# Summing the adaLN gate by feature block in the merge loop, with transposes in place of selection products

## The edit

Each of the four column groups now sums 256 features of its own over all inputs, so a gate unit holds 256 of the inputs for 1024 features, and a block of 1024 features takes four iterations. Both gate units of an iteration stand in a row after the fourth product unit. After a block, ScalarE copies TR once and TensorE turns it with two transposes, after the fifth product unit; VectorE adds bias and multiplies for eight feature tiles at once. The host arranges the gate's weights accordingly. TensorE's merge loop is written out in Python instead of a hardware loop, and ScalarE and VectorE have two loops with one iteration written out behind each. The number of gate matmuls and the loads stay.

```diff
+            def gate_unit(v, w):
+                for kk in range(2):
+                    for j in range(4):
+                        at = AW * (4 * kk + j)
+                        mm = pe.matmul(TR[32 * j:32 * j + 32, 0:AW], cpad[:, 2 * v + kk, :], w[:, at:at + AW],
+                                       start=(v == 0 and kk == 0), stop=(v == 7 and kk == 1), tile_position=(0, 32 * j))
+                return mm
...
-                    if c in (1, 3):
-                        s = (c - 1) // 2
-                        pe.wait_ge(gate_loaded[s], 16 * it + 16)
-                        if s == 0 and not first:
-                            pe.wait_ge(gpart_ready, it)
-                        ada_unit(TR, gate_ring[:, s, :], s).then_inc(gate_used, 1)
-                    if c == 5:
-                        pe.wait_ge(gpart_ready, it + 1)
-                        if not first:
-                            pe.wait_ge(gbias_ready, it)
-                        select(SC, 0).then_inc(gsel_done, 1)
-
-            merge(0, first=True)
-            with pe.Fori(1, 8) as it:
+                    if c == 3:
+                        if block == 1 and at == 0:
+                            pe.wait_ge(gpart_ready, 1)
+                        for s in range(2):
+                            pe.wait_ge(gate_loaded[s], 16 * it + 16)
+                            gate_unit(2 * at + s, gate_ring[:, s, :]).then_inc(gate_used, 1)
+                    if c == 4 and at == 3:
+                        pe.wait_ge(gpart_ready, block + 1)
+                        if block == 1:
+                            pe.wait_ge(gbias_ready, 1)
+                        for t in range(2):
+                            mm = pe.transpose(SC[:, 128 * t:128 * t + 128], part[:, 0, 128 * t:128 * t + 128], ident[:, :])
+                        mm.then_inc(gsel_done, 1)
+
+            for it in range(8):
                 merge(it)
...
-                    if c == 4:
-                        act.wait_ge(gate_used, 2 * it + 2)
+                    if c == 3 and block is not None:
+                        act.wait_ge(gate_used, 8 * block + 8)
                         act.activation(part[:, 0, :], TR[:, 0:AW], ACT.Copy).then_inc(gpart_ready, 1)
```

More of the change, by code:

```diff
@@ L583, in _, with merge @@
             pe.wait_ge(yaf_ready, 8)
-            def merge(it, first=False):
+            def merge(it):
                 a = 12 + it
+                block, at = divmod(it, 4)
                 for c in range(6):
@@ L635, in _ @@
             sum_squares(sig_b, True)
-            pe.wait_ge(gate_ready, 8)
+            pe.wait_ge(gate_ready, 2)
             pe.wait_ge(out_gated, 2 * KT - 2)
@@ L853, in merge_hi, with merge @@
                 act.activation(m_hi[:, bass.ds(n, 1), :], m_f[:, :].unsqueeze(1), ACT.Copy).then_inc(mhi_ready, 1)
-            def merge(it, first=False):
+            def merge(it, first=False, block=None):
                 a = 12 + it
@@ L871, in merge @@
                     split(a, c + 3, after_ya=True)
-                    if c == 4:
-                        act.wait_ge(gate_used, 2 * it + 2)
+                    if c == 3 and block is not None:
+                        act.wait_ge(gate_used, 8 * block + 8)
                         act.activation(part[:, 0, :], TR[:, 0:AW], ACT.Copy).then_inc(gpart_ready, 1)
             merge(0, first=True)
-            with act.Fori(1, 8) as it:
+            with act.Fori(1, 3) as it:
                 merge(it)
+            merge(3, block=0)
+            with act.Fori(4, 7) as it:
+                merge(it)
+            merge(7, block=1)
             merge_hi(KT - 1)
@@ L1232, in merge @@
                         merge_lo(2 * it + c // 3 - 1)
[L1233 to L1240, removed]
+                if block is None:
+                    return
+                dve.wait_ge(gsel_done, block + 1)
+                tiles = slice(8 * block, 8 * block + 8)
+                got = SC[:, 0:256].rearrange("p (t j r) -> p j t r", t=2, j=4)[:, :, :, 0:NC]
+                to = gate_g[:, tiles, :].rearrange("p (j t) n -> p j t n", t=2)
+                bias = vecs[:, V_ADAB + 32 + 8 * block:V_ADAB + 40 + 8 * block].rearrange("p (j t) -> p j t", t=2)
+                post = vecs[:, V_GPOST + 8 * block:V_GPOST + 8 * block + 8].unsqueeze(2).to_broadcast([128, 8, NC])
+                dve.tensor_tensor(to, got, bias.unsqueeze(3).to_broadcast([128, 4, 2, NC]), ALU.add).then_inc(gbias_ready, 1)
+                dve.wait_ge(gbias_ready, block + 1)
+                dve.tensor_tensor(gate_g[:, tiles, :], gate_g[:, tiles, :], post, ALU.mult).then_inc(gate_ready, 1)
             merge(0, first=True)
-            with dve.Fori(1, 8) as it:
+            with dve.Fori(1, 3) as it:
                 merge(it)
+            merge(3, block=0)
+            with dve.Fori(4, 7) as it:
+                merge(it)
+            merge(7, block=1)
             merge_lo(KT - 1)
@@ L1265, in out_tile @@
                 split(a, c + 2, after_ya=True)
-            dve.wait_ge(gate_ready, 8)
+            dve.wait_ge(gate_ready, 2)
             out_tile(20, 0, 0, first=True)
@@ L1357 @@
     ada0 = np.stack([u for p in range(8) for c in (D_MODEL + AW * p, AW * p) for u in ada_units(c)])
-    ada1 = np.stack([u for p in range(8) for u in ada_units(2 * D_MODEL + AW * p)])
+    ada1 = aw[:, 2 * D_MODEL:].reshape(8, 2, 128, 2, 4 * AW).transpose(3, 0, 2, 1, 4).reshape(16, 128, UNIT)
     head, trig, ident, sel, cnt = constants()
```

## The program it belongs to

```python
mod = silu(c) @ ada_w + ada_b                 # (9, 2048) @ (2048, 6144)
shift, scale, gate = split(mod, 3, axis=-1)
h = rmsnorm(x, g_pre) * (1 + scale[:, None]) + shift[:, None]
...
gates = sigmoid(h @ w_merge + b_merge)
g_a, g_b = split(gates, 2, axis=-1)
out = rmsnorm((g_a * ya + g_b * yb) @ w_out, g_post)
y = x + gate[:, None] * out
```

## Baseline

| | |
|---|---|
| measured, median of three | 974.0 us |
| profiled execution: its own time, its span | 972.49 us, 970.6 us |
| TensorE matmul busy | 931.2 us (96%) |
| VectorE, ScalarE busy | 519.1 us (53%), 419.9 us (43%) |
| granted TensorE clock, mean | 0.98 |
| merge stage, 656 to 689 us: TensorE, VectorE, ScalarE busy | 33.00, 14.65, 12.14 us of 33.00 |
| in the same stretch: granted clock, DMA share | 1.00, 0.64 |

### Its profile

The page is one execution under the profiler, slowest core; times in us unless marked ns, Lnnn a source line. Parts: engine busy times, 40 slices in busy tenths (PEclk is TensorE's granted clock), DMA queues, the critical chain, the costliest instruction groups (busy, mean ns, idle before and its releaser), DMA issues.

```text
span 970.6 us, 19247 instructions
## 1 busy us (share of the span) xinstructions
PE 931.2 (96%) x7854; PEld 880.3 (91%) x7854; DVE 519.1 (53%) x689; ACT 419.9 (43%) x527; POOL 54.8 (6%) x38
## 2 busy tenths in 40 slices
PE   4678999999999999999999999999999999999997
PEld 1346999999999999999999999999999999999997
DVE  5422476666766667667555334443444444446664
ACT  3211565465655555545334443333343343344330
POOL 0000001101010110103111000000000000000000
PEclk9687999999999999999999999999999999999999
DMA  9999668576585855865554566567476466545535
GB/s 374 419 377 421 269 245 290 184 296 224 179 306 173 319 196 205 302 232 179 186 191 180 177 267 251 180 254 256 138 281 237 169 259 223 209 150 184 187 131 179
DMA packets 40855, 229.97 MB, mean 237 GB/s; under 512 B 8816, under 2 KB 12272, under 8 KB 13936
## 3 DMA queue, kind: packets, MB, share of 16 engines
q1 hardware_dynamic: 40816, 229.39, 64.0%
HBM read 217.16 MB, written 12.22 MB: 236 GB/s over the span
## 4 chain that ended last, share of the span: by engine, by line
PE 86%; DMA 6%; DVE 5%; ACT 1%; issue 1%; SPq 0%; DVEq 0%; ACTq 0%
PE bank L383 26%; PE bank L384 26%; PE bank L385 25%; DMA ada_ring<-ada 5%; PE bank L366 3%; DVE s_t L1055 2%; DVE w_lo L961 2%; PE bank L572 1%; PE bank L509 1%; PE bank L375 1%; DMA sel<-sel_in 1%; PE bank L534 1%; DVE raw L1285 0%; PE bank L510 0%; PE bank L495 0%
## 5 line engine op out<-in xcount | busy, mean ns | idle before, releaser
L383 PE MATMUL bank<-h_hi,w_hi 128*128 128x264 f32 x1504 | 434.6, 289 | 3.1 <-DVE w_lo L961 2.5
L384 PE MATMUL bank<-h_lo,w_hi 128*128 128x264 f32 x1504 | 427.4, 284 | 0.0
L385 PE MATMUL bank<-h_hi,w_lo 128*128 128x264 f32 x1488 | 422.4, 284 | 0.0
L961 DVE TENSOR_TENSOR w_lo<-raw,w_hi 128x2048 fp32r<-128x2048 f32 x133 | 304.4, 2289 | 181.4 <-PE bank L385 179.4
L383 PEld LDWEIGHTS bank<-h_hi,w_hi 128*128 128x128 f32 x1504 | 284.5, 189 | 11.4 <-DVE w_lo L961 5.9
L384 PEld LDWEIGHTS bank<-h_lo,w_hi 128*128 128x128 f32 x1504 | 284.7, 189 | 0.3
L385 PEld LDWEIGHTS bank<-h_hi,w_lo 128*128 128x128 f32 x1488 | 280.2, 188 | 0.0
L667 ACT ACTIVATE w_hi<-raw 128x2048 fp32r<-128x2048 f32 x134 | 256.2, 1913 | 17.0 <-PE bank L385 15.0
L383 PE MATMUL bank<-yb_hi,w_hi 128*128 128x264 f32 x256 | 73.4, 287 | 0.0
L383 PE MATMUL bank<-m_hi,w_hi 128*128 128x264 f32 x256 | 72.7, 284 | 0.0
L366 PE MATMUL bank<-ada_ring,cpad 128*32 128x256 f32 x512 | 44.1, 485 | 29.7 <-DMA ada_ring<-ada 29.7
(11 more groups left out here) (180 smaller groups left out, 901.0 us busy)
## 6 DMA issues: line engine op xcount, KB each, us to landing
raw<-stream SPq DMA_DIRECT2D x136, 1024.0 KB, 4.9
ada_ring<-ada SPq DMA_DIRECT2D x32, 1024.0 KB, 9.1
gate_ring<-ada SPq DMA_DIRECT2D x16, 1024.0 KB, 7.9
s_t<-sret SPq DMA_DIRECT2D x8, 1024.0 KB, 4.9
v_all<-v_dram SPq DMA_DIRECT2D x8, 1024.0 KB, 7.0
nret_s<-s_t SPq DMA_DIRECT2D x8, 1024.0 KB, 8.1
x_t<-xT SPq DMA_DIRECT2D x1, 2112.0 KB, 7.9
raw<-x_tok SPq DMA_DIRECT2D x1, 2048.0 KB, 8.1
```

The costliest lines, as they stand in the source:

```text
L383: pe.matmul(out, wh[:, cols], hi[:, k, :], start=(k == 0), stop=False)
L384: pe.matmul(out, wh[:, cols], lo[:, k, :], start=False, stop=False)
L385: mm = pe.matmul(out, wl[:, cols], hi[:, k, :], start=False, stop=(k == depth - 1))
L961: dve.tensor_tensor(lo, raw[:, c % 3, :], hi.bitcast(f32), ALU.subtract).then_inc(lo_ready, 1)
```

## Expected

The prediction took TensorE alone to bound the merge stage: 3.7 (selections) + 2.2 (pairing) - 1.2 (transposes) = 4.7 us less, perhaps a few tenths more, giving 969.0 us, with a range of 965.5 to 972.5 us.

## On the chip

Faster: a run takes 0.62% less time than it did.

The kernel after the change takes 967.53 us (median of six runs, 963.85 to 969.1), the kernel before 973.24 us in as many runs. The ratio is 0.9938 with a 95% interval of 0.9924 to 0.9953: some 6 us less, within 4.6 and 7.4 us. Of all executions behind the times in this document one stands apart: with TensorE's loop written out and nothing else, one of twelve took 2325.31 us, without a profile that could show why, and the ratio of that kernel leaves it out.

What follows compares the result with a forecast made beforehand.

Steps and rivals of the forecast that it cites:

- What bounds the stage: Merge stage: TensorE alone is the limit, busy 33.00 us of a 33 us stretch; savings on other engines are hidden.
- The selections: Merge stage: eight selections go, each costing 0.46 us of TensorE's time; 3.7 us less.
- The pairing: Merge stage: two gate units in a row save 0.2 to 0.35 us an iteration, some 2.2 us in eight.
- The transposes: Merge stage: two blocks of two transposes come in, 0.6 us a block, 1.2 us more in all.
- The loop written out: TensorE's merge loop: constants may give a few tenths; fetch stalls of 1 us an iteration would make it 977 us.

## Review

### Why the forecast held, and which of its terms were mis-sized

The forecast was 969.0 us where the kernel before took 974.0 us, in a range of 965.5 to 972.5 us, from a sum of 4.7 us less and perhaps a few tenths more; measured are 967.53 us beside 973.24 us.

- **What bounds the stage.** The forecast took TensorE as the only limit where the change acts. It is: TensorE is busy for 295.60 us of 295.60 us in the stage after the change, at a granted clock of 1.00. The stage became 5.61 us shorter (301.16 to 295.55 us), the stage behind it kept its length, and the medians differ by 5.71 us. So the main cause of the gain is that TensorE has less to do between its products in the merge stage: the eight selections are gone (3.39 us) and the gate's units stand in pairs (2.66 us), and the transposes take little of it back (0.44 us).
- **The selections.** The forecast put their removal at 3.7 us, from a step of 0.49 us in place of 0.12 us and one slow step behind it. With the selections put back into the kernel after, as added work that nothing waits for, the stage grew by 3.39 us. The mechanism held; the term was 0.3 us too large, and 0.09 us of that is the slow step behind the last selection, which falls into the next stage.
- **The pairing.** The forecast put it at 0.2 to 0.35 us an iteration, 2.2 us in all. With the pairing alone made in the kernel before, the stage fell by 2.66 us; with it alone undone in the kernel after, it rose by 2.66 us. That is 0.33 us an iteration, near the upper end of the forecast's saving, so its middle was too low by 0.5 us in all. The starts show where the 0.33 us come from. One time fewer in an iteration, 0.21 us pass ahead of a unit where one product follows another after 0.12 us: 0.09 us. One time fewer, the step from the first product behind a unit to the second takes 0.23 us (593.33 to 593.56 after the change) in place of 0.12 us: 0.11 us. The rest, 0.13 us, lies between a unit's first start and the next product: 1.00 us for a single unit (665.59 to 666.59), 1.87 us for a pair (663.44 to 665.31), not twice as much. The Trainium skill's page TensorEngine Tiling (Array Packing), section Key Properties, says that changing the tiling mode, but not just the tile, drains the engine. The trace agrees as far as the entry goes: the gate's units, on a quarter of the columns, are entered after 0.21 to 0.22 us, while the selections and the transposes, which use the array as the products do, are entered after 0.12 to 0.13 us. That a drain is what takes this time is not shown by a run here; the step behind is slow after the selections and the transposes too.
- **The transposes.** This is the step that failed: the forecast gave a block of two transposes 0.6 us, 1.2 us for both blocks, since they move 128 columns where a selection moves 9. They cost 0.22 us a block, 0.44 us in all. The runs agree with this price: from the loop alone written out (301.16 us) to the kernel after with its units apart (298.21 us) the stage falls by 2.95 us, which is selections against transposes, and 3.39 - 2.95 is again 0.44 us. What the forecast had wrong is the measure: a block's transposes move fourteen times the columns of a selection and cost half of its 0.46 us. The trace suggests that the number of records does. Two transposes leave two matmul records (x2), two selection products leave four (x4), each with a weight load of its own (0.14 us in a transpose, 0.19 us in a selection). The records of a transpose are not short (272 ns), but they overlap with their neighbours. No run changes the number of records alone, so this reason stays a reading; but in an earlier stage of the kernel before, four transposes in a row, which leave four records, take 0.44 us from start to start, near the 0.37 us of two selection products. The two transposes ahead of them there take 0.22 us, so the trace of the kernel before already had a row for this term, far below 0.6 us.
- **The loop written out.** The forecast hoped for a few tenths from constants in the waits, and named as the way to a slower time a stall of 1 us an iteration in fetching eight times the code. (The first iteration was written out already ahead of the loop, so the eight copies are four times the stage's code.) Neither came. With the loop written out alone the stage took 301.16 us, exactly as with the loop, and the time 972.38 us beside 972.94 us. Its profile shows the larger code in the instruction queue (46 packets and 0.75 MB where there were 31 and 0.51 MB), but no gap on TensorE, which is busy for all of the stage (301.20 us of 301.20). That the loop moved 0.24 MB less also suggests that its seven iterations did not fetch their code anew each time. The Trainium skill's page Runtime: NRT & Kernel Launch, section Instruction fetch mechanics, says that straight code is fetched ahead and that a taken branch to code outside the window stalls. The trace agrees with the first half, as the straight stage has no gap; of the second nothing shows here, as the looped and the straight stage are equally long.

The parts close on the whole: 3.39 for the selections, plus 2.66 for the pairing, less 0.44 for the transposes, is 5.61 us, the measured change of the stage. The forecast's 4.7 us fell 0.9 us short of it, of which 0.8 us is the transposes; the selections, 0.3 us too high, and the pairing, 0.5 us too low, nearly cancel.

### What to carry to other kernels

Where TensorE is busy without a gap, read what an insertion costs from the distance of the starts around it, the slow step behind it included, and multiply: here that gave each part within 0.5 us, save the transposes, which were priced by the columns that they move (1.2 us forecast, 0.44 us measured). Look for rows of the same instruction in other stages before pricing it by its shape: here they were in the trace before the change. Put insertions that use another column tiling next to each other: joining two of them saved 0.33 us each time here. For products that only add up and turn partial sums, ask whether the accumulation can do the adding, so that one transposing pass for many features is left.

### What the runs showed that was not expected

An fp32 transpose of 128x128 leaves one matmul record and one weight load in the trace, where a selection product, in fp32 too and from the same tile `part`, leaves two of each. (The stage's main products leave one of each; their tiles are declared float32r in the kernel, though the view prints f32 for both.) The rows of both in the view by line, for the kernel after its transposes and for the kernel before its selections, are these (engine, operation, number of records, shortest, median and longest duration in ns, first and last start in us):

```profile
L614 PEld LDWEIGHTS bank<-ident,part x4: 138/140/142, 709.8 to 857.7; 128*128 128x128 f32 x4
L614 PE MATMUL bank<-ident,part x4: 272/272/273, 709.9 to 857.8; 128*128 128x128 f32 x4
```

```profile
L375 PEld LDWEIGHTS bank<-sel,part x96: 186/192/333, 21.6 to 866.8; 128*128 128x128 f32 x96
L375 PE MATMUL bank<-sel,part x96: 175/257/384, 21.6 to 866.8; 128*128 128x9 f32 x96
```

The kernel after issues four such transposes and has four records; the kernel before issues 48 selection products (two in each of 24 selections) and has 96 of each kind. A pair of transposes puts 0.13 us between two products and a pair of selection products 0.37 us, although the transposes move fourteen times the columns. The Trainium skill's page TensorE: Matmul & The Clock Gate, Part 4: PE-mode transpose, gives about 275 ns for a 128x128 transpose in a kernel, measured in bf16; the trace has 272 ns for fp32, and what such a transpose cost in the stream of products was 0.11 us, less than half of that.

The kernel before has transposes of this shape in an earlier stage. Its timeline there shows two in a row, then four, and the product behind them:

```profile
119.63 0.38 PE L492 MATMUL bank<-ident,qk_t 128*128 128x128 f32 x2
119.85 0.60 PE L495 MATMUL bank<-ident,v_t 128*128 128x128 f32 x4
120.29 0.60 PE L497 MATMUL bank<-qk_t 128*128 128x256 f32 x2
```

From start to start the two take 0.22 us (119.63 to 119.85) and the four 0.44 us (119.85 to 120.29), 0.11 us each as in the merge stage after the change.
